# A transformer step's feed-forward by seven block products for eight, its activated rows through DRAM

## The chip, the cores and the metric

One core of a Trainium2 chip runs the whole program. The metric is the device time of one execution in microseconds (us). The engines are PE (matmuls; PEld its weight loads), DVE (VectorE), ACT (ScalarE), POOL (GpSimd) and SP, which here only issues DMAs, in order, each behind the waits written ahead of it.

## The reference, cut to what matters

1024 prompt rows and 64 sample rows of 1024 features go through a mixed layer (sparse attention beside a gated unit), attention over a memory, and a feed-forward; the change is in the last of them and at the end of the second.

```python
def ffn(x, g_pre, w1, w2, g_post):      # x: 1088 rows x 1024, w1: 1024 x 4096, w2: 4096 x 1024
    h = rms_norm(x, g_pre)
    return rms_norm(jnp.square(jax.nn.relu(h @ w1)) @ w2, g_post)
xp = xp + ffn(xp, ...)                  # and the same for the 64 sample rows
```

All inputs are float32. Each product of the feed-forward is made of three: both operands are split into a rounded high part and the rest, and high x high, low x high and high x low are summed.

## The kernel before

The program is a row of stages, each a block in which the five engines run their own lists and meet at the end. The stage ahead of the feed-forward is `memory_attend` (L1859). It leaves the normed input of the feed-forward, transposed, in `c.hth` (high) and `c.htl` (low): 8 tiles of 128 features by 1088 rows. Its SP list also loads the first four tiles of w1 (L1899), POOL splits two of them, and PE already makes blocks 0 and 1 (rows 0 to 767) of the first two up products there (`next_product`, L1688).

`feed_forward` (L2128) goes in 16 steps of two tiles of 128 of the 4096 hidden features. A step's `up` makes the two tiles by `gemm_features` (L182): 8 feature tiles x 3 products x 3 blocks of rows (384, 384, 320 columns), 72 matmuls for one tile. ACT takes the result out of PSUM through a ReLU, DVE squares it, ACT and DVE split it (`f_fh`, `f_fl`). `down` of the step before multiplies the split rows by two tiles of w2, 512 columns at a time: 96 matmuls for the prompt rows and 8 for the sample rows, and DVE adds each 128 x 512 result to `f_y` in SBUF (L2296). PE goes up(s), down(s - 1), up(s + 1), so that it never waits for the splitting between.

Weights come through the ring `c.w`: two raw slots of 128 x 1024 filled by SP (L145), ACT writes the high part (`split_hi`, L153), POOL the low part (`split_lo`, L159); the next load into a raw slot waits for both parts of the tile that was there (L140). At the end the `Epilogue` (L1531) works through nine tiles of rows: ACT squares (L1596), POOL makes the reciprocal root (L1603, L1605), DVE scales and adds the residual (L1619, L1628), SP stores.

## Time and profile before

| | |
|---|---|
| three runs, us | 1650.96, 1651.49, 1653.11 (median 1651.49) |
| span of the profiled execution, us | 1647.7 |
| PE busy (share of the span) | 1560.6 us (95%), 8411 matmuls |
| PEld, DVE, ACT, POOL busy | 83%, 54%, 38%, 29% |
| DMA | 108.29 MB, 66 GB/s over the span |
| feed-forward's block begins (its first POOL instruction) | 875.92 us |

Times inside the program are counted from the start of the span. A busy time is the union of an engine's instructions; matmuls overlap, so the time that one takes in a stream is read from the distance between starts, not from the length given for one. An instruction's line can be that of a helper (L190 is inside `gemm_features`). No separate time of the profiled execution is given; its span is 3.8 us under the median of the runs.

### The profile page before, as it was taken

Reading aid. Unit: us, or ns where it says so; the run is one execution under the profiler, and the core shown is the slowest. Engines: PE = TensorE matmul, PEld = TensorE weight load, DVE = VectorE, ACT = ScalarE, POOL = GpSimd, SP = SyncE. Lnnn points to the kernel's source line nnn. Section 1 sums busy time; section 2 is a strip of 40 time slices with the busy share of each in tenths; the row PEclk is TensorE's granted clock in tenths of the full one; section 3 lists DMA queues with packets and bytes.
Section 4 is the critical chain, followed back from the end, with each engine's and each line's share of the span. In section 5 each row is a group of like instructions: output and inputs, shape, how many; then the busy total and the mean of one; then the engine's idle time right before and its main releaser. Section 6 shows DMA issues by size and latency. Waiting matters only on the chain. (4 is left out here: it accounts for less than half of the span.)

```text
span 1647.7 us, 23104 instructions
## 1 busy us (share of the span) xinstructions
PE 1560.6 (95%) x8411; PEld 1359.8 (83%) x8411; DVE 896.7 (54%) x1517; ACT 621.7 (38%) x1283; POOL 474.1 (29%) x328
## 2 busy tenths in 40 slices
PE   5988999999799989999899999999999999999997
PEld 4965999878566668898678888999888999988886
DVE  6248999998556565416474344333444333444436
ACT  6356576963667742326343121211212121111121
POOL 5223111128766342110224111221211222112133
PEclk9999999999899999999999999999999999999999
DMA  6212311121111044230432101111110111111106
GB/s 210 73 65 63 85 52 39 52 67 52 53 31 31 14 141 140 64 115 14 146 123 85 50 26 51 51 43 46 38 50 26 51 51 38 51 38 40 37 29 196
DMA packets 88199, 108.29 MB, mean 66 GB/s; under 512 B 6080, under 2 KB 65216, under 8 KB 88128
## 3 DMA queue, kind: packets, MB, share of 16 engines
q1 hardware_dynamic: 88128, 107.35, 21.0%
q8 instruction: 44, 0.72, 0.2%
q14 instruction: 27, 0.22, 0.0%
HBM read 88.05 MB, written 19.28 MB: 65 GB/s over the span
## 5 line engine op out<-in xcount | busy, mean ns | idle before, releaser
L159 POOL TENSOR_TENSOR w_lo_ring<-w_raw_ring,w_hi_ring 128x1024 fp32r<-128x1024 f32 (+1 forms) x97 | 235.4, 2435 | 771.4 <-ACT w_hi_ring L153 770.8
L2296 DVE TENSOR_TENSOR f_y<-f_y,ps 128x512 f32<-128x512 f32 x252 | 172.9, 686 | 210.6 <-PE ps L2381 210.6
L190 PE MATMUL ps<-hth,w_hi_ring 128*128 128x320 f32 (+3 forms) x1144 | 265.0, 331 | 6.1 <-POOL w_lo_ring L159 3.0
L190 PE MATMUL ps<-hth,w_lo_ring 128*128 128x320 f32 (+3 forms) x1144 | 264.4, 331 | 0.0
L190 PE MATMUL ps<-htl,w_hi_ring 128*128 128x320 f32 (+3 forms) x1144 | 263.9, 330 | 0.0
L2381 PE MATMUL ps<-w_hi_ring,f_fh 128*128 128x512 f32 x576 | 225.5, 395 | 4.3 <-DVE f_y L2296 2.7
L2381 PE MATMUL ps<-w_lo_ring,f_fh 128*128 128x512 f32 (+1 forms) x576 | 219.5, 390 | 0.0
L190 PEld LDWEIGHTS ps<-hth,w_hi_ring 128*128 128x128 f32 (+1 forms) x1144 | 197.9, 188 | 9.4 <-issue 7.5
L2381 PE MATMUL ps<-w_hi_ring,f_fl 128*128 128x512 f32 x512 | 199.6, 390 | 0.0
L190 PEld LDWEIGHTS ps<-hth,w_lo_ring 128*128 128x128 f32 (+1 forms) x1144 | 197.9, 188 | 0.7
L190 PEld LDWEIGHTS ps<-htl,w_hi_ring 128*128 128x128 f32 (+1 forms) x1144 | 197.4, 187 | 0.6
L153 ACT ACTIVATE w_hi_ring<-w_raw_ring 128x1024 fp32r<-128x1024 f32 (+1 forms) x91 | 94.5, 1054 | 240.4 <-PE ps L2381 225.7
L2280 DVE TENSOR_TENSOR f_sq<-f_relu 128x384 f32<-128x384 f32 (+1 forms) x96 | 62.1, 677 | 191.9 <-ACT f_relu L2241 191.8
L2241 ACT ACTIVATE f_relu<-ps 128x768 f32<-128x768 f32 x64 | 36.5, 623 | 281.0 <-PE ps L190 280.9
L2381 PEld LDWEIGHTS ps<-w_hi_ring,f_fh 128*128 128x128 f32 x576 | 108.1, 188 | 38.2 <-DVE f_y L2296 13.3
L2381 PEld LDWEIGHTS ps<-w_lo_ring,f_fh 128*128 128x128 f32 (+1 forms) x576 | 104.7, 182 | 24.0
L1083 DVE TENSOR_SCALAR_CACHE_REDUCE p_junk<-mask,p_cand 128x512 uint8<-128x512 f32 (+3 forms) x132 | 117.0, 943 | 12.3 <-DVE p_bits L1107 12.0
L2381 PEld LDWEIGHTS ps<-w_hi_ring,f_fl 128*128 128x128 f32 x512 | 96.1, 188 | 19.2
L1412 DVE CUSTOM_DVE_ANT_0 h_s<-ps,mask 128x128 f32<-128x128 f32 (+8 forms) x72 | 52.2, 725 | 58.7 <-PE ps L1437 58.2
L2287 DVE TENSOR_TENSOR f_fl<-f_sq,f_fh 128x384 fp32r<-128x384 f32 (+1 forms) x96 | 64.8, 704 | 21.8 <-ACT f_fh L2250 21.8
L886 ACT ACTIVATE p_act_junk<-mask,p_neg_t 128x384 int8<-128x384 int16 (+5 forms) x96 | 73.3, 772 | 7.2 <-DVE mask L1120 7.2
L2250 ACT ACTIVATE f_fh<-f_sq 128x1088 fp32r<-128x1088 f32 x32 | 35.7, 1115 | 80.7 <-DVE f_sq L2280 80.7
(260 smaller groups left out, 2563.0 us busy)
## 6 DMA issues: line engine op xcount, KB each, us to landing
w_raw_ring<-in_w SPq DMA_DIRECT2D x64, 512.0 KB, 3.8
w_raw_ring<-in_w_in SPq DMA_DIRECT2D x24, 512.0 KB, 3.8
n_xin<-in_x_prompt SPq DMA_DIRECT2D x8, 512.0 KB, 5.7
w_raw_ring<-in_w_o SPq DMA_DIRECT2D x8, 512.0 KB, 4.0
oe_x<-in_x_prompt SPq DMA_DIRECT2D x8, 512.0 KB, 4.7
x<-oe_new SPq DMA_DIRECT2D x8, 512.0 KB, 5.2
me_x<-x SPq DMA_DIRECT2D x8, 512.0 KB, 4.1
x<-me_new SPq DMA_DIRECT2D x8, 512.0 KB, 5.0
```

The source lines that it names most:

```text
L153: act.activation(self.hi[:, slot, 0:width], self.raw[:, g % 2, 0:width], ACT.Copy).then_inc(self.hi_done, 1)
L159: pool.tensor_tensor(self.lo[:, slot, 0:width], self.raw[:, g % 2, 0:width], self.hi[:, slot, 0:width].bitcast(F32), ALU.subtract).then_in ...
L190: last = pe.matmul(c.ps[0:width, bank + b, 0:size], part[:, slot, k * width:(k + 1) * width], x[:, k, o:o + size], start=(k == 0 and n == ...
L886: act.activation(act_junk[0:r, j % 2, 0:n], act_scores(j, low), ACT.Sign, bias=neg_t[0:r, now, j:j + 1], accum_out=sums[0:r, j:j + 1]).the ...
L1083: dve.tensor_scalar(junk[0:P, j % 2, 0:LIM[t]], score(t), cand[:, j:j + 1].bitcast(F32), None, op, ALU.add, accum_out=count[:, j:j + 1]).t ...
L1412: dve.tensor_tensor_reduce(out=s.rearrange("p (b n) -> p b n", b=n), in0=ps[0:r, 2 * (g % 2):2 * (g % 2) + n, 0:LIM[i] // n], in1=c.mask[0 ...
L2241: act.activation(dst, src, ACT.Relu).then_inc(relu_done, 1)
L2250: act.activation(fh[:, s % 2, j, 0:T], sq[:, :], ACT.Copy).then_inc(f_hi, 1)
L2280: dve.tensor_tensor(sq[:, n], relu[:, n], relu[:, n], ALU.mult).then_inc(sq_done, 1)
L2287: dve.tensor_tensor(out, sq[:, n], fh[:, s % 2, j, n].bitcast(F32), ALU.subtract).then_inc(f_lo, 1)
L2296: dve.tensor_tensor(out, out, ps[:, u % 2, :], ALU.add).then_inc(y_added, 1)
L2381: last = pe.matmul(dst, x, w, start=(start and i == 0), stop=(stop and i == len(mms) - 1))
```

## The change

The feed-forward's two matrices are cut into 2 x 2 blocks, and both products are made by Strassen's scheme in Winograd's form: seven products of half size in each dimension in place of eight, with sums of blocks ahead of and behind them.

Up: the normed input, features x rows, is cut in four quarters (512 features x 544 rows, all 1088 rows), w1 in four (512 x 2048). Four sums t1 to t4 of the input's quarters are made once by DVE, t1's first two steps at the end of `memory_attend`, and split. A step s = 0 to 15 takes tile s of the first half of w1's columns and tile s of the second half. Step 0 is made plainly, as before. From step 1 on POOL makes four sums of the two tiles' halves, ACT and POOL split seven operands, and PE makes seven products (`up(s, i)`), each of 24 matmuls of 272 columns (4 feature tiles x 3 x 2). The products stand in four pairs of PSUM banks; ACT and DVE add them up to the four blocks C11, C12, C21, C22, with ReLU and square, into `hq`. DVE then makes the four sums (D3, D1, D2, D4) that the down product needs, and SP stores the prompt rows' seven operands of the step (A11, S2, A12, S3, S1, A22, S4; 128 x 512 each) in DRAM, `c.hd`. The sample rows stay in SBUF (`hs`).

Down: all of w2 is loaded into SBUF as four quarters, where the input and the sums stood. Seven products i, each over 16 tiles j, make 112 rounds q: SP loads one stored operand tile into one of four raw slots, ACT and DVE split it, DVE makes the sum of w2's quarters where one is needed (two subtractions for i = 1, one for i = 3, 4, 5), ACT and POOL split that, and PE makes 12 matmuls of 512 columns, summed in PSUM over the 16 tiles. Results leave PSUM once for a product. The sample rows' product (`side`) is made in plain float32, in 64 matmuls of 512 columns with 64 columns of weights, two halves into different partitions of one bank. The epilogue takes five tiles between the last rounds and four after them.

Semaphores of the first two stages are given back by one clear on POOL in `memory_attend`. The core of the diff (what it removes is printed above):

```diff
-def memory_attend(c, m, w, rooms):
+def memory_attend(c, m, w, rooms, t1_room):
...
+    c.t1r, c.t_raw = t1_room.put("f_t1r", [P, 4, HALF_T]), sem("f_t_raw")
...
-                c.w.load(sync, 8 + n, by_features(c.w1[0])[n])
+                c.w.load(sync, 8 + n, up_tiles(c)[n])
...
+            dve.wait_ge(e.lo_done, NT)
+            dve.tensor_tensor(c.t1r[:], quarter(c.hth, 0, 1).bitcast(F32), quarter(c.hth, 0, 0).bitcast(F32), ALU.subtract).then_inc(c.t_raw, 1)
+            dve.wait_ge(c.t_raw, 1)
+            dve.tensor_tensor(c.t1r[:], c.t1r[:], quarter(c.htl, 0, 1).bitcast(F32), ALU.add).then_inc(c.t_raw, 1)
...
-def feed_forward(c, m):
+FOLD = DFF // P // 2
+HALF_T = T // 2
+BLOCK_T = HALF_T // 2
+HALF_D = D // 2
+HALF_P = SEQ // 2
+
+def quarter(x, d, t):
+    return x[:, 4 * d:4 * d + 4, HALF_T * t:HALF_T * t + HALF_T]
+
+def up_tiles(c):
+    w1 = c.w1[0].rearrange("(k p) n -> p k n", p=P)
+    return [w1[:, :, f * P:(f + 1) * P] for s in range(FOLD) for f in (s, FOLD + s)]
...
+def feed_forward(c, low_at, h_at, ring_at):
...
+            def load_up(s):
+                sync.wait_ge(op_lo, op_at(s, 0))
+                for n in (2 * s, 2 * s + 1):
+                    sync.dma_start(c.w.raw[:, w1_raw(n), :].rearrange("p (k n) -> p k n", k=KD), up_tiles(c)[n]).then_inc(c.w.loaded[w1_raw(n)], 16)
...
+            def store_first(s):
+                if s:
+                    sync.wait_ge(c11_sq, s)
+                else:
+                    sync.wait_ge(plain_sq, 1)
+                store(s, "A11", hq[:, 0, 0:HALF_P])
+            def store_rest(s):
+                sync.wait_ge(mix_done, mix_at(s, "D3"))
+                store(s, "S3", mixed[:, 2, :])
+                if s:
+                    sync.wait_ge(mix_done, mix_at(s, "R21"))
+                else:
+                    sync.wait_ge(plain_sq, 2)
+                store(s, "A12", hq[:, 1, 0:HALF_P])
+                store(s, "A22", hq[:, 1, HALF_P:SEQ])
+                sync.wait_ge(mix_done, mix_at(s, "D1"))
+                store(s, "S1", mixed[:, 0, :])
+                sync.wait_ge(mix_done, mix_at(s, "D2"))
+                store(s, "S2", mixed[:, 1, :])
+                sync.wait_ge(mix_done, mix_at(s, "D4"))
+                store(s, "S4", mixed[:, 3, :])
...
+            def load_h(q):
+                i, j = q // NJ, q % NJ
+                if q >= 4:
+                    sync.wait_ge(h_lo, q - 3)
+                else:
+                    sync.wait_ge(op_lo, UP)
+                sync.wait_ge(h_out[H_OPS[i]], 16 * (j + 1))
+                sync.dma_start(raw[:, q % 4, :], h_at_dram(H_OPS[i], j)).then_inc(h_in[q % 4], 16)
...
+            store_first(0)
+            store_rest(0)
+            for s in range(1, FOLD):
+                if s >= 2:
+                    store_rest(s - 1)
+                    load_up(s)
+                if s == FOLD - 1:
+                    sync.wait_ge(op_used, op_at(s, 0) + 1)
+                    for b in range(2):
+                        load_w2("11", b)
+                        load_w2("12", b)
+                    for q in range(4):
+                        load_h(q)
+                store_first(s)
+            sync.wait_ge(op_used, op_at(FOLD - 1, 2) + 1)
+            for b in range(2, 4):
+                load_w2("11", b)
+                load_w2("12", b)
+            store_rest(FOLD - 1)
+            for q in range(4, DOWN):
+                ...
+                load_h(q)
...
+                def low(i):
+                    o = op_at(s, i)
+                    pool.wait_ge(op_hi, o + 1)
+                    pool.tensor_tensor(op_l[:, slot_of(o), :], op_raw(s, i), op_h[:, slot_of(o), :].bitcast(F32), ALU.subtract).then_inc(op_lo, 1)
+                low(0)
+                base = 4 * (s - 1)
+                w1_loaded(pool, 2 * s)
+                w1_loaded(pool, 2 * s + 1)
+                if s > 1:
+                    wait_slot(pool, op_at(s, 5))
+                pool.tensor_tensor(s1_raw(s), raw[:, 2 * w1_raw(2 * s + 1), :], raw[:, 2 * w1_raw(2 * s + 1) + 1, :], ALU.add).then_inc(op_sum, 1)
+                pool.wait_ge(op_sum, base + 1)
+                pool.tensor_tensor(op_raw(s, 3), s1_raw(s), raw[:, 2 * w1_raw(2 * s), :], ALU.subtract).then_inc(op_sum, 1)
+                pool.wait_ge(op_sum, base + 2)
+                pool.tensor_tensor(op_raw(s, 1), raw[:, 2 * w1_raw(2 * s) + 1, :], op_raw(s, 3), ALU.subtract).then_inc(op_sum, 1)
+                if s == 1:
+                    for i in (1, 2, 3):
+                        low(i)
+                wait_slot(pool, op_at(s, 4))
+                pool.tensor_tensor(op_raw(s, 4), raw[:, 2 * w1_raw(2 * s), :], raw[:, 2 * w1_raw(2 * s + 1), :], ALU.subtract).then_inc(op_sum, 1)
+                if s > 1:
+                    for i in (1, 2, 3):
+                        low(i)
+                for i in (4, 5, 6):
+                    low(i)
...
+            for q in range(DOWN):
+                o = q_op(q) + 1
+                pool.wait_ge(op_hi, o + 1)
+                pool.tensor_tensor(op_l[:, slot_of(o), :], w2_raw(q // NJ, q % NJ), op_h[:, slot_of(o), :].bitcast(F32), ALU.subtract).then_inc(op_lo, 1)
...
+            def first_copy(s):
+                act.wait_ge(op_used, op_at(s, 0) + 1)
+                if s > 1:
+                    act.wait_ge(mix_done, mix_at(s - 1, "V"))
+                act.activation(split2(first[:]), room(s, "A"), ACT.Copy).then_inc(first_done, 1)
+            def c11(s):
+                act.wait_ge(op_used, op_at(s, 2) + 1)
+                act.wait_ge(h_out["A11"], 16 * s)
+                act.wait_ge(mix_done, mix_at(s - 1, "D4"))
+                act.activation(split2(hq[:, 0, 0:HALF_T]), room(s, "A"), ACT.Relu).then_inc(c11_relu, 1)
+                act.wait_ge(c11_relu, s)
+                act.activation(hq[:, 0, 0:HALF_T], hq[:, 0, 0:HALF_T], ACT.Square).then_inc(c11_sq, 1)
...
+            for i in range(4):
+                high(1, i)
+            plain(0)
+            plain(1)
+            t_high(2)
+            t_high(1)
+            for i in range(4, 7):
+                high(1, i)
+            first_copy(1)
+            t_high(3)
+            c11(1)
+            t_high(4)
+            for s in range(2, FOLD):
+                for i in range(7):
+                    high(s, i)
+                first_copy(s)
+                c11(s)
...
+            def mix_first(s):
+                dve.wait_ge(first_done, s)
+                leave(s, 3, early[:], first[:])
+                dve.wait_ge(mix_done, mix_at(s, "V"))
+                if s == 1:
+                    dve.wait_ge(op_lo, op_at(1, 5) + 1)
+                leave(s, 1, late3[:], early[:])
+                dve.wait_ge(mix_done, mix_at(s, "W3"))
+                leave(s, 4, early[:], early[:])
+            def mix_middle(s):
+                dve.wait_ge(mix_done, mix_at(s, "U3"))
+                dve.wait_ge(h_out["A22"], 16 * s)
+                leave(s, 5, hq[:, 1, HALF_T:T], early[:])
+                leave(s, 5, hq[:, 0, HALF_T:T], late3[:])
+                square(s, "C22", hq[:, 1, HALF_T:T])
+                square(s, "C12", hq[:, 0, HALF_T:T])
+                dve.wait_ge(mix_done, mix_at(s, "R12"))
+                dve.wait_ge(c11_sq, s)
+                combine(s, "D3")
+            def mix_last(s):
+                dve.wait_ge(h_out["A12"], 16 * s)
+                leave(s, 6, hq[:, 1, 0:HALF_T], early[:])
+                square(s, "C21", hq[:, 1, 0:HALF_T])
+                dve.wait_ge(mix_done, mix_at(s, "R21"))
+                combine(s, "D1")
+                combine(s, "D2")
+                combine(s, "D4")
...
+            t_sum(2, t1r, t1r[:], quarter(c.htl, 0, 0).bitcast(F32))
+            t_sum(3, t2r, quarter(c.hth, 1, 1).bitcast(F32), t1r[:])
+            t_sum(4, t2r, t2r[:], quarter(c.htl, 1, 1).bitcast(F32), ALU.add)
+            t_sum(5, t3r, t2r[:], quarter(c.hth, 0, 0).bitcast(F32))
+            t_sum(5, t4r, quarter(c.hth, 1, 0).bitcast(F32), t2r[:])
+            t_low(t2l, t2r, t2h, 1)
+            t_sum(6, t3r, t3r[:], quarter(c.htl, 0, 0).bitcast(F32))
+            t_low(t1l, t1r, t1h, 2)
+            t_low(t3l, t3r, t3h, 3)
+            t_sum(7, t4r, t4r[:], quarter(c.htl, 1, 0).bitcast(F32), ALU.add)
+            dve.wait_ge(plain_sq, 2)
+            for name in PLAIN_MIX:
+                combine(0, name)
+            t_low(t4l, t4r, t4h, 4)
+            for s in range(1, FOLD - 1):
+                mix_first(s)
+                mix_middle(s)
+                mix_last(s)
...
+            def h_low(q):
+                o = q_op(q)
+                dve.wait_ge(op_hi, o + 1)
+                dve.tensor_tensor(op_l[:, slot_of(o), :], raw[:, q % 4, :], op_h[:, slot_of(o), :].bitcast(F32), ALU.subtract).then_inc(h_lo, 1)
...
+            def w2_combine(q):
+                i, j = q // NJ, q % NJ
+                if i == 1:
+                    dve.wait_ge(w2_in[j // 4], W2_LOADS["22"])
+                    dve.wait_ge(side_mm, 1 + j // 8)
+                    dve.tensor_tensor(w12[:, j, :], w12[:, j, :], w11[:, j, :], ALU.subtract).then_inc(w2_sum, 1)
+                    dve.wait_ge(w2_sum, 2 * j + 1)
+                    dve.tensor_tensor(w12[:, j, :], w22[:, j, :], w12[:, j, :], ALU.subtract).then_inc(w2_sum, 1)
+                elif i in W2_SUMS:
+                    o = q_op(q) + 1
+                    wait_slot(dve, o)
+                    dve.wait_ge(w2_sum, w2_sums(1, NJ - 1))
+                    a, b = {3: (w12, w11), 4: (w22, w12), 5: (w21, w12)}[i]
+                    dve.tensor_tensor(op_r[:, slot_of(o), :], a[:, j, :], b[:, j, :], ALU.subtract).then_inc(w2_sum, 1)
...
+                pe.wait_ge(op_lo, o + 1)
+                out = room(s, X_OF[i])
+                xh, xl = X[i]
+                for k in range(4):
+                    n = slice(k * P, (k + 1) * P)
+                    for q, (w, x) in enumerate(((op_h, xh), (op_h, xl), (op_l, xh))):
+                        for b in range(2):
+                            last = pe.matmul(out[:, b, :], w[:, slot_of(o), n], x[:, k, BLOCK_T * b:BLOCK_T * b + BLOCK_T],
+                                             start=(i != 2 and k == 0 and q == 0), stop=(k == 3 and q == 2), skip_group_check=(i == 2))
+                last.then_inc(op_used, 1)
...
+            def side(files):
+                for f in files:
+                    for half in range(2):
+                        w = ((w11, w12), (w21, w22))[f // FOLD][half]
+                        last = pe.matmul(ps[DEC * half:DEC * half + DEC, SIDE_BANK, :], hs[:, f, :], w[:, f % FOLD, :], start=(f % FOLD == 0), stop=(f % FOLD == FOLD - 1))
+                last.then_inc(side_mm, 1)
...
+                o = q_op(NJ * i + j)
+                n = slice(t * P, t * P + P)
+                hh, hl, wh, wl = op_h[:, slot_of(o), n], op_l[:, slot_of(o), n], op_h[:, slot_of(o + 1), :], op_l[:, slot_of(o + 1), :]
+                for x, (a, b) in enumerate(((hh, wh), (hl, wh), (hh, wl))):
+                    last = pe.matmul(ps[:, 4 * (i % 2) + t, :], a, b, start=(i not in (2, 6) and j == 0 and x == 0), stop=(j == NJ - 1 and x == 2),
+                                     skip_group_check=(i in (2, 6)))
                 return last
...
+            for j in range(2):
+                c.w.wait(pe, j)
+                gemm_features(c, pe, j, 2 + 3 * j, blocks=(2, )).then_inc(plain_done, 1)
+            for s in range(1, FOLD):
+                for i in range(7):
+                    up(s, i)
+            pe.wait_ge(mix_done, mix_at(FOLD - 1, "U3"))
...
```

`SUM_OF`, `op_raw` and `slot_of` place the operands: eight slots of 128 x 512 for each of the high, low and raw parts, used round by round. `high(s, i)` is ACT's copy of an operand into its high part, behind the tile's DMA or the POOL sum.

## Rows read from the trace of the kernel before

**Rows 1.** PE, PEld, DVE, ACT, POOL busy; PEclk; DMA share; GB/s

```profile
900.00:1000.00 100.00, 99.61 (x518) 89.65 (x518) 41.03 (x67) 19.54 (x24) 20.20 (x9) 1.00 0.16 47
...
885.00:890.00 5.00, 3.63 (x15) 3.64 (x16) 4.90 (x5) 0.50 (x1) 3.79 (x2) 0.75 0.36 112
```

**Rows 2.** Timeline: start, length, engine, line: the block, the end; last the chain of waits

```profile
871.96 0.69 DVE L1658 TENSOR_TENSOR htl<-ps,hth 128x512 fp32r<-128x512 f32 x1 [2.60 <-ACT hth L1654]
...
875.92 7.79 POOL L2225 MEMSET f_y<- 128x9216 f32 x1 [12.79 <-POOLq L1887]
...
1637.08 0.39 PE L2381 MATMUL ps<-w_lo_ring,f_fh 128*128 128x512 f32 x1
...
1643.33 1.23 DVE fe_new L1628
```

**Rows 3.** Timeline of PE, matmuls of 512, 320 and 384 columns in a stream

```profile
1212.12 0.39 PE L2381 MATMUL ps<-w_hi_ring,f_fl 128*128 128x512 f32 x1
...
1214.39 0.39 PE L2381 MATMUL ps<-w_lo_ring,f_fh 128*128 128x512 f32 x1
...
880.14 0.31 PE L190 MATMUL ps<-hth,w_hi_ring 128*128 128x320 f32 x1
...
883.07 0.31 PE L190 MATMUL ps<-hth,w_lo_ring 128*128 128x320 f32 x1
```

**Rows 4.** Timeline of PE after a wait, 384, 384 and 320 columns by turns

```profile
886.37 0.75 PE L190 MATMUL ps<-hth,w_hi_ring 128*128 128x384 f32 x3 [2.98 <-POOL w_lo_ring L159]
...
888.32 1.11 PE L190 MATMUL ps<-hth,w_hi_ring 128*128 128x384 f32 x3
...
889.23 1.11 PE L190 MATMUL ps<-htl,w_hi_ring 128*128 128x384 f32 x3
...
890.99 0.65 PE L190 MATMUL ps<-hth,w_hi_ring 128*128 128x384 f32 x3
```

**Rows 5.** PE, float32 of 256 columns: timeline, last one line's lengths in ns

```profile
733.11 1.89 PE L2051 MATMUL ps<-m_k,m_q 128*128 128x256 f32 x8
...
503.58 1.08 PE L1510 MATMUL ps<-h_pt,h_v 128*64 128x256 f32 x8
...
L2051 PE MATMUL ps<-m_k,m_q x72: 379/379/631, 733.1 to 785.7; 128*128 128x256 f32 x64, 128*64 128x256 f32 x8
```

**Rows 6.** One line's instructions: count, shortest/median/longest ns

```profile
L2296 DVE TENSOR_TENSOR f_y<-f_y,ps x252: 673/687/690, 913.7 to 1564.5; 128x512 f32<-128x512 f32 x126
...
L1628 DVE TENSOR_TENSOR fe_new<-fe_new,fe_x x9: 1216/1224/1226, 1603.8 to 1643.3; 128x1024 f32<-128x1024 f32 x8, 64x1024 f32<-64x1024 f32 x1
...
L1619 DVE SCALAR_TENSOR_TENSOR fe_new<-f_y,fe_rs,fe_g x9: 1272/1279/1285, 1602.5 to 1642.0; 128x1024 f32<-128x1024 f32 x8, 64x1024 f32<-64x1024 f32 x1
...
L159 POOL TENSOR_TENSOR w_lo_ring<-w_raw_ring,w_hi_ring x97: 1436/2408/3527, 13.7 to 1590.7; 128x1024 fp32r<-128x1024 f32 x96, 128x576 fp32r<-128x576 f32 x1
...
L153 ACT ACTIVATE w_hi_ring<-w_raw_ring x91: 685/1061/1080, 12.6 to 1589.5; 128x1024 fp32r<-128x1024 f32 x90, 128x576 fp32r<-128x576 f32 x1
...
L145 SPq DMA_DIRECT2D w_raw_ring<-in_w x64: 333/357/399, 738.0 to 1570.5; - x64
...
L1582 SPq DMA_DIRECT2D x<-me_new x9: 320/432/585, 809.7 to 861.0; - x9
```

**Rows 7.** Timeline: DVE and POOL on two SBUF inputs at one time

```profile
883.35 5.71 DVE L2287 TENSOR_TENSOR f_fl<-f_sq,f_fh 128x384 fp32r<-128x384 f32 x3 [1.18 <-ACT f_fh L2250]
...
883.67 5.12 POOL L159 TENSOR_TENSOR w_lo_ring<-w_raw_ring,w_hi_ring 128x1024 fp32r<-128x1024 f32 x2
...
889.31 1.43 DVE L2280 TENSOR_TENSOR f_sq<-f_relu 128x384 f32<-128x384 f32 x3
```

**Rows 8.** DMA issues (KB each, median us to landing); GB/s in 2.5 us slices

```profile
w_raw_ring<-in_w SPq DMA_DIRECT2D x64, 512.0 KB, 3.8
...
o_vp<-p_stage SPq DMA_DIRECT2D x8, 256.0 KB, 2.0
...
GB/s 0 0 0 210 0 0 0 0 0 0 0 0 75 230 115 0 0 62 147 0 0 0 149 61 0 0 0 0 0 0 0 21 212 187 0 0 0 210 0 0
```

More of the change, by code:

```diff
@@ L21 @@
 from contextlib import ExitStack
+import functools
 F32 = mybir.dt.float32
@@ L1910, in _ @@
         def _(pool):
+            numbers = [s.num for s in c.passing]
+            assert numbers == list(range(numbers[0], numbers[-1] + 1))
+            pool.sem_clear(range(numbers[0], numbers[-1] + 1))
             for n in range(AHEAD, 8):
@@ L2214, in _ @@
+            for p in range(sum(q + 4 < DOWN for q in END_AT), NT):
+                if p + 2 < NT:
+                    e.load(sync, p + 2)
+                e.store(sync, p)
             e.all_stored(sync)
@@ L2229, in _ @@
-            for t in range(NT + 1):
-                e.pool_step(pool, t)
+            for s in range(1, FOLD):
[24 more added lines that the diff above has]
+                    low(i)
@@ new lines, in _, with y_end @@
+            for q in range(3, DOWN):
+                i, j = q // NJ, q % NJ
+                if j == 3 and i - 1 in (1, 3, 4, 5):
+                    y_leave(i - 1)
+                    if i == 5:
+                        side_leave()
+                w2_combine(q)
+                h_low(q)
+                if q in END_AT:
+                    e.dve_step(dve, END_AT[q])
+            def y_end(x):
+                dve.wait_ge(end_mm, x + 1)
+                dve.tensor_tensor(y0[:, 1, x, :], y0[:, 1, x, :], ps[:, x, :], ALU.add).then_inc(dve_left, 1)
@@ L2423 @@
+            for j in range(NJ - 4, NJ):
+                down_ready(LAST, j)
+            for t in range(4):
+                for j in range(NJ - 4, NJ):
+                    last = down(LAST, j, t)
+                last.then_inc(end_mm, 1)
+    c.w.end(2 * FOLD)
 _INS = ["x_prompt", "x_sample", "cache_attn_k", "cache_attn_v", "cache_idx_k", "cache_mem_k", "cache_mem_v", "mem_prompt",
```

547 lines of the change are left out of this document (332 added, 215 removed).

## The prediction

> **What bounds the kernel now.** I read the busy time by stretch first: in the feed-forward PE is busy 99.6 of 100 us and no other engine over 42 [rows 1], so the stage is PE's stream of matmuls and nothing waits long. The stage lasts from its block's start at 875.9 to the last matmul at 1637.1, fed until 1637.5: 761.6 us. What follows is the last tile's epilogue and its store, 10.2 us to the end of the span [rows 2]. So the question is what the new stream of matmuls takes, and whether PE still finds its operands ready. The runs' median lies 3.8 us over the span; the sum is made in the span's time and 3.8 added.
>
> **Matmuls, alone.** Ten starts of 512 columns are 2.27 us apart, so one takes 0.227; twenty of 320 take 2.93, 0.1465 each [rows 3]. The line through both is 0.0125 us and 0.419 ns a column, and 272 columns come to 0.1265. No row has 272. Below, 0.1245 would be by columns alone (272/320 of 0.1465); above, 0.1465 if something other than columns sets the pace at 320. I take the line, since the shorter of its two rows shows no step. Step 0: 2 tiles x 24 x 0.1465 = 7.0. Up: 15 steps x 168 x 0.1265 = 318.8, 21.25 a step and 3.04 a product. Down: 112 rounds x 12 x 0.227 = 305.1, 2.72 a round. Side: float32 of 256 columns, eight in 1.89 with 0.38 for the last one's length, is 0.216 each, that is two cycles a column at 2.4 GHz; with 64 columns of weights, two halves into different partitions, eight took 1.08, so that a pair costs 0.200 [rows 5]. 512 columns: 0.43 a pair, 32 pairs 13.8. If the halves don't run side by side, 27.5. Total 644.7: the matmuls alone are 116.9 shorter than before.
>
> By the Trainium skill (FP8 and Floating Point Precision, TensorE Precision Notes) true float32 takes four passes through the array. The rows show two cycles a column. By the page the side product would take 27.5 rather than 13.8, and the sum would be 13.7 higher.
>
> **Up, a step's start.** The tiles of w1 for step s are now issued in SP's list behind `store_rest(s - 1)`. The last wait there is for D4 of step s - 1, and D4 needs product 6 of that step. There are only the two raw slots, and all seven operands of step s come from them. So from the last matmul of a step (time 0) PE stands until a whole chain has run:
> - DVE. From product 5 on, C22, C12, R22, R12 and D3 are queued: PSUM adds of 544 columns 0.72 (512 took 0.687), squares 0.78 (a 1024 of that form took 1.28), D3 0.69 (1024 took 1.22, 512 by its slope) [rows 6], 3.7 in all beside product 6's 3.04. Then C21, R21, D1, D2, D4: 3.57. With 0.05 to 0.1 at each of eight dependent steps D4 is there at 4.7.
> - SP: the store of S4 0.43, then two loads at 0.36 [rows 6]. The first is issued at 5.15. Queued behind the wait are only these loads; who waits for them is every engine.
> - DMA: 512 KB of w1 lands after 3.8 [rows 8], at 8.95. The second is behind it: at the 210 to 230 GB/s that such loads show [rows 8], 2.3 more, 11.25. If both overlap freely, 9.3; if five stores of 256 KB (2.0 each alone) are still ahead, 12 to 14.
> - ACT's high part 0.63 and POOL's low part 1.28 (576 and 1024 columns took 0.685 and 1.061 on ACT, 1.436 and 2.408 on POOL) [rows 6]: product 0 starts at 11.0.
> - Product 1 needs S2, POOL's third sum, and its low part stands behind the fourth: five POOL instructions of 1.33 with their semaphores from 11.25, so 17.9. Product 0 lies inside that wait even at half the clock.
> - Products 1 to 6: 18.2, and their operands come faster (1.33) than PE takes them (3.04).
>
> After 3.0 us without work PE's clock fell shortly into the next run: 1088 columns took 0.91 in place of 0.50, the 1.2 GHz level, from about 887.8 to 891.0 [rows 4], granted clock 0.75 in that stretch [rows 1]. That cost 1.5. Here I put 1.0 a step, as most of the low time falls on product 0, which is hidden; the ends are 0 and 2.4 (all of product 1 at 0.227).
>
> 17.9 + 0.1 + 18.2 + 1.0 = 37.2 a step, of which 21.25 are matmuls: 15.95 idle or slow. Steps 2 to 15: 14 x 37.2 = 520.8. The bounds of a step: 34.8 (both loads together, DVE not late, full clock) and 42 (stores ahead, low clock longer).
>
> The Trainium skill (TensorE: Matmul & The Clock Gate, HAM oscillation) describes a loop whose PE waits for a DMA in each turn and says that every burst then starts at the low clock. The rows agree that a wait is followed by the low level, 0.75 granted. By the page product 1 would start low in all 14 steps, 2.4 each for 1.0; it is the third rival's first part.
>
> **Up, step 1.** The two sums in the memory stage stand on DVE behind the last low part, which ends at 872.65 [rows 2]. A sum of 128 x 2176 is 2.42 by the slope of rows 6, so 877.5: the block that ended at 875.9 ends 1.7 later. Then DVE has eleven more such sums and splits (26.6), four of them behind ACT. POOL works at the same time on two SBUF inputs, and so does DVE: there, three DVE instructions that take 1.43 alone took 5.71 beside two POOL ones of 2.5 [rows 7], one waiting for the other. Each POOL instruction (eleven, 1.28) then lies in series with a DVE one. Alone the chain to t4's low part would end 36 us after the block's start, with step 1 at 40; taking turns it ends near 51, and product 6, which also needs V behind it on DVE, at 52 to 55. I take 52 for steps 0 and 1 (bounds 40 and 60). DVE's late start adds 1.5 to step 2.
>
> **Down.** A round has 2.72. ACT's two copies take 1.26, a 256 KB load needs 96 GB/s against 210 seen, and the raw slots run four rounds ahead: hidden, and if that cover went, PE would wait the difference in each of 112. DVE and POOL share SBUF: for i = 1, 3 x 0.69 + 1.28 = 3.35, so 16 x 0.63 = 10 over PE; for i = 3, 4, 5, 1.38 + 1.28 = 2.66, at the edge: 4 for hand-overs (0 to 12). PSUM leaves with ACT and DVE behind the next product's first rounds: nothing. At the start, C21 of step 15 stands behind two more low parts on DVE, 1.7 late for the third of round 0's four row tiles. The semaphore clear on POOL costs nothing: POOL is idle there.
>
> **End.** The last four tiles follow each other 2.72 apart on PE, 3.2 apart on DVE (0.69 + 1.28 + 1.22): two tiles late, then ACT, POOL, DVE and store as now. 11.0.
>
> **Sum.** 875.9 + 1.7 + 52 + 520.8 + 1.5 + 1.7 + 305.1 + 13.8 + 14 + 11.0 = 1797.5; with 3.8, 1801. Of 117 us won in matmuls 14 x 15.95 = 223 are given back by the starts of steps and some 40 by step 1 and the shared port.
>
> **Rivals.**
> - The short chain: loads land together, DVE is not late, POOL and DVE don't hinder each other. 14 x 2.4 + 12 + 14 less: 1742. For it: a load alone lands in 3.8. Against it: the stores in the same queue and rows 7.
> - The long chain: product 1 low in every step (+20), or 272 columns at 0.1465 (2520 x 0.02 = +50), or stores ahead of the loads (+3 a step, +42). One or two of them: 1820 to 1890, as one number 1850. For it: five stores within 3 us ahead of the loads.
> - Faster: the loads of w1 run ahead of the sums. If operands were ready when a step ends, 14 x 15.95 would go: 1578. It decides at 10.7 us a step less (150/14), a wait of 5.3. Against it: D4 in SP's order, and DMA, ACT and POOL alone are 3.8 + 0.63 + 1.28 = 5.7.
> - The seven products don't run seven eighths of the columns: a count of matmuls in the new trace would show it; nothing speaks for it.
>
> **How the numbers follow.** Forecast 0.60, with its own range 1755 to 1850; short chain 0.16; long chain 0.19; faster 0.04; the last one or no change 0.01. The range 1735 to 1875 leaves out the faster case and the ends of the two others. A change under 0.2% can't be told from none here. Faster 0.04, same 0.01, slower 0.95.
>
> **What would show it.** In the changed kernel: 14 PE waits of about 11 us, released by POOL's low part, a second one of 0 to 3 within each step; SP's loads of w1 directly behind the store of S4; PE busy near 60% between 930 and 1450 and over 95% behind it; granted clock under 1 at every step's start. 272 columns 0.1265 apart. If the step's period is under 26.5, or the w1 loads are issued while PE works, the prediction is wrong.

## The result, and the profile after

| | before | after |
|---|---|---|
| median of the runs, us | 1652.3 (1650.96 to 1653.2, 4 runs) | 1803.43 (1801.98 to 1806.52, 4 runs) |
| span of the profiled execution, us | 1647.7 | 1801.4 |
| PE busy, matmul records | 1560.6 us (95%), 8411 | 1513.5 us (84%), 8579 |

The ratio is 1.092 (95% interval 1.0901 to 1.0939): slower by 151 us, with PE working 47 us less. The forecast was 1801.

What answers to [rows 1], the busy time by stretch of the changed kernel (columns as there): steps 0 and 1, steps 2 to 15, the first of the down stage, its middle, the end.

```profile
880.00:940.00 60.00, 34.55 (x211) 33.49 (x209) 43.89 (x30) 18.18 (x22) 29.37 (x12) 0.79 0.24 79
940.00:1440.00 500.00, 332.28 (x2358) 326.21 (x2358) 124.99 (x203) 82.75 (x147) 195.86 (x157) 0.83 0.28 90
1440.00:1460.00 20.00, 13.44 (x46) 10.58 (x47) 10.20 (x14) 2.19 (x4) 4.61 (x4) 0.83 1.03 378
1460.00:1740.00 280.00, 278.40 (x1230) 215.19 (x1229) 155.47 (x181) 117.36 (x193) 129.74 (x94) 1.00 0.38 116
1740.00:1802.00 62.00, 45.30 (x193) 36.74 (x191) 46.87 (x37) 24.78 (x44) 33.12 (x31) 0.92 0.53 170
...
1086.00:1092.00 6.00, 5.78 (x24) 5.47 (x24) 0.00 (x0) 2.17 (x5) 5.84 (x5) 0.50 0.00 0
1092.00:1112.00 20.00, 18.29 (x144) 18.10 (x144) 6.25 (x10) 2.86 (x6) 6.50 (x6) 1.00 0.04 15
```

Read the second row first: for 500 us no engine is near full, PE has 66%, DVE 25%, POOL 39%. When nothing is busy and the time is long, a chain with waits sets it. Its place is in PE's own waits of that stretch (engine and line, what it waited for, us in total, times, longest):

```profile
PE ps L2757 <- POOL w_lo_ring L2420: 178.9, 28, 12.5
```

28 waits are two for each of 14 steps. The chain of waits over one step's start (start, length, what) shows what is behind POOL:

```profile
1074.87 0.72 DVE f_hq L2590
1075.62 0.73 DVE f_hq L2594
1076.37 0.70 DVE f_mixed L2579
...
1077.17 0.70 DVE f_mixed L2582
...
1077.96 0.69 DVE f_mixed L2585
...
1079.05 0.46 SPq L2328
...
1079.55 6.00 DMA w_raw_ring<-in_w
...
1085.87 1.24 POOL f_op_r L2428
...
1087.18 1.28 POOL f_op_r L2430
...
1088.53 1.27 POOL f_op_r L2432
1089.80 1.24 POOL f_op_r L2437
1091.04 1.24 POOL w_lo_ring L2420
...
1092.42 0.62 PE ps L2757 x3
```

Every piece but the last is no matmul. C21 and its square R21 on DVE, D1, D2, D4, then SP issues the loads of w1, the second of which lands 6.0 later, then POOL's four sums and the low part of operand 1. Product 0 lies inside (next row, timeline of PE), and the chain's end to its next end is a step:

```profile
1086.02 0.79 PE L2757 MATMUL ps<-hth,w_hi_ring 128*128 128x272 f32 x2 [11.55 <-POOL w_lo_ring L2420]
1092.42 0.49 PE L2757 MATMUL ps<-hth,w_hi_ring 128*128 128x272 f32 x2 [0.63 <-POOL w_lo_ring L2420]
```

Product 1 of the step before started at 1056.17, 36.25 earlier. Step 1's last matmuls end at 928.5 and the down stage starts at 1438.35: 509.9 for 14 steps, 36.4 each, against 21.25 of matmuls by the forecast's price.

What answers to [rows 3], timeline of PE in a stream; pairs of 272 columns start 0.25 apart, so one takes some 0.125 (0.126 over products 1 to 6 of a step, 143 starts in 18.01):

```profile
1101.54 0.41 PE L2757 MATMUL ps<-f_t3h,w_hi_ring 128*128 128x272 f32 x2
1101.79 0.41 PE L2757 MATMUL ps<-f_t3l,w_hi_ring 128*128 128x272 f32 x2
```

And to [rows 8], the DMA issues (count, KB each, median us to landing); it was 3.8 there:

```profile
w_raw_ring<-in_w SPq DMA_DIRECT2D x32, 512.0 KB, 5.4
```

### The profile page after: what moved, and what is told of

Same layout as the page of the kernel before. It is cut to its first block, busy times and chain, and to the rows that moved or that the text cites. A ratio compares the mean times of both kernels' runs of the same rounds, so it can differ in the third digit from the quotient of the medians.

```text
span 1801.4 us, 23315 instructions
## 1 busy us (share of the span) xinstructions
PE 1513.5 (84%) x8579; PEld 1309.2 (73%) x8579; DVE 954.6 (53%) x1479; ACT 723.2 (40%) x1517; POOL 693.8 (39%) x542
## 4 chain that ended last, share of the span: by engine, by line
PE 27%; DVE 8%; POOL 7%; DMA 6%; issue 2%; ACT 1%; SPq 1%; DVEq 0%; POOLq 0%; ACTq 0%
PE ps L2780 15%; PE ps L2757 11%; DMA w_raw_ring<-in_w 5%; DVE f_hq L2590 2%; POOL w_lo_ring L2420 2%; PE ps L2766 2%; DVE f_hq L2594 1%; POOL f_op_r L2430 1%; POOL f_op_r L2432 1%; DMA w_raw_ring<-hd 1%; POOL f_op_r L2437 1%; POOL f_op_r L2428 1%; DVE f_mixed L2582 1%; DVE f_mixed L2579 1%; DVE f_mixed L2585 1%
## 5 line engine op out<-in xcount | busy, mean ns | idle before, releaser
L2757 PE MATMUL ps<-hth,w_hi_ring 128*128 128x272 f32 x360 | 91.6, 342 | 188.0 <-POOL w_lo_ring L2420 184.3
L2780 PE MATMUL ps<-w_hi_ring 128*128 128x512 f32 x448 | 177.0, 395 | 13.9 <-DVE w_lo_ring L2654 5.6
L2780 PE MATMUL ps<-w_hi_ring,w_lo_ring 128*128 128x512 f32 x448 | 175.8, 392 | 0.0
L2780 PE MATMUL ps<-w_lo_ring,w_hi_ring 128*128 128x512 f32 x448 | 175.8, 392 | 0.0
L160 POOL TENSOR_TENSOR w_lo_ring<-w_raw_ring,w_hi_ring 128x1024 fp32r<-128x1024 f32 (+1 forms) x35 | 85.5, 2445 | 212.8 <-ACT w_hi_ring L154 212.3
L2463 ACT ACTIVATE w_hi_ring<-w_raw_ring 128x512 fp32r<-128x512 f32 x45 | 27.9, 619 | 285.5 <-DMA w_raw_ring<-in_w 279.6
L2522 ACT ACTIVATE w_hi_ring<-w_raw_ring 128x512 fp32r<-128x512 f32 x112 | 70.5, 629 | 157.0 <-PE ps L2780 120.0
L2446 POOL TENSOR_TENSOR w_lo_ring<-f_w,w_hi_ring 128x512 fp32r<-128x512 f32 x64 | 92.9, 1459 | 103.4 <-ACT w_hi_ring L2528 103.3
L191 PE MATMUL ps<-hth,w_hi_ring 128*128 128x384 f32 (+4 forms) x424 | 107.3, 339 | 4.5 <-PEq L1896 2.4
L191 PE MATMUL ps<-htl,w_hi_ring 128*128 128x384 f32 (+4 forms) x424 | 105.7, 335 | 0.0
L191 PE MATMUL ps<-hth,w_lo_ring 128*128 128x384 f32 (+4 forms) x424 | 105.6, 335 | 0.0
```

Source lines behind the costliest of these rows:

```text
L160: pool.tensor_tensor(self.lo[:, slot, 0:width], self.raw[:, g % 2, 0:width], self.hi[:, slot, 0:width].bitcast(F32), ALU.subtract).then_in ...
L191: last = pe.matmul(c.ps[0:width, bank + b, 0:size], part[:, slot, k * width:(k + 1) * width], x[:, k, o:o + size], start=(k == 0 and n == ...
L2446: pool.tensor_tensor(op_l[:, slot_of(o), :], w2_raw(q // NJ, q % NJ), op_h[:, slot_of(o), :].bitcast(F32), ALU.subtract).then_inc(op_lo, 1)
L2463: act.activation(op_h[:, slot_of(o), :], op_raw(s, i), ACT.Copy).then_inc(op_hi, 1)
L2522: act.activation(op_h[:, slot_of(o), :], raw[:, q % 4, :], ACT.Copy).then_inc(op_hi, 1)
L2757: last = pe.matmul(out[:, b, :], w[:, slot_of(o), n], x[:, k, BLOCK_T * b:BLOCK_T * b + BLOCK_T], start=(i != 2 and k == 0 and q == 0), st ...
```

## The experiments

Two series. The first goes from the changed kernel: it moves the loads, to tell apart what the 14 waits hang on, and it tests two terms of the sum. The second takes away, from the best of the first, what then waits.

The stages ahead of the feed-forward, which no edit touches, end up to 5.5 us apart from run to run. So beside each median stands the length from the block's first sum on DVE to the end of the span, from the one profiled execution. That is one execution, up to 2.4 us off its kernel's median: the profiled one of loads_first took 1618.45, 2.1 over it, and every difference against loads_first contains that. Where the two columns differ by a few us, neither is read closer.

| kernel | median, us | block's first sum at | from there to the end | against |
|---|---|---|---|---|
| changed kernel | 1803.43 | 878.83 | 922.6 | |
| loads_first | 1616.3 | 878.89 | 737.8 | -184.8, changed kernel |
| loads_after_A22 | 1779.98 | 877.67 | 898.2 | -24.4, changed kernel |
| stores_behind | 1790.55 | 879.76 | 909.5 | -13.1, changed kernel |
| side_eighth | 1782.72 | 883.13 | 899.7 | -22.9, changed kernel |
| step1_pool_small | 1798.94 | 881.70 | 916.1 | -6.5, changed kernel |
| loads_split | 1605.44 | 879.57 | 722.2 | -15.6, loads_first |
| down_start | 1606.99 | 880.32 | 724.7 | -13.1, loads_first |
| end_spread | 1618.22 | 881.23 | 735.8 | -2.0, loads_first |
| step1_order | 1614.88 | 881.64 | 732.0 | -5.8, loads_first |
| all_four | 1590.51 | 878.15 | 709.2 | -28.6, loads_first |
| three | 1589.38 | 879.84 | 707.7 | -30.1, loads_first |

**loads_first.** The loads stand ahead of all stores of a step:

```diff
                 if s >= 2:
                     store_rest(s - 1)
-                    load_up(s)
+                if s < FOLD - 1:
+                    load_up(s + 1)
...
                 store_first(s)
```

> The two loads of w1 for step s + 1 stand in SP's list ahead of every store of step s, so they wait for the low parts of step s (both raw slots read) and no longer for D4. Theory (the step's start is one serial chain from D4 over SP, DMA, ACT and POOL to product 1): the chain lies beside the matmuls, the period falls from 36.2 to 21.5 to 23 us, 14 steps give back about 190, 1803 becomes 1605 to 1625. Rival A (POOL and DVE taking turns is the real limit: eleven POOL instructions of 1.35, ten us of DVE and a load of 6 in series): period 28 to 31, 1690 to 1730. Rival B (the gain is lost behind it, the down stage's start waits for the weights of w2 in any case): period near 22 but the time above 1650.

1616.3 us, ratio to the kernel before 0.9788 (0.9771 to 0.9804): the order of two entries in SP's list was worth 187 us, and the seven products now are faster than the eight, by 2%. The chain of waits over one step of it:

```profile
1011.54 0.38 SPq L2328
1011.97 5.38 DMA w_raw_ring<-in_w
1017.68 1.26 POOL f_op_r L2429
1019.01 1.30 POOL f_op_r L2431
1020.38 1.75 POOL f_op_r L2433
1022.13 1.73 POOL f_op_r L2438
1023.86 9.77 POOL w_lo_ring L2421 x6
1033.65 0.38 SPq L2328
```

D4 is gone from it. The next load comes 22.1 behind the first, and from 995.62 to 1218.57, ten steps, it is 22.30 a step: above PE's 21.25, because the loop of the raw slots (loads 5.4 to 6.1, four sums and six low parts on POOL 15.9) is just longer. Rival A (28 to 31) and rival B fall.

**loads_after_A22.** The loads between the stores of A22 and S1, ahead of the waits for D1, D2 and D4:

```diff
                 store(s, "A22", hq[:, 1, HALF_P:SEQ])
+                if 1 <= s < FOLD - 1:
+                    load_up(s + 1)
                 sync.wait_ge(mix_done, mix_at(s, "D1"))
...
-                    load_up(s)
```

> The loads of w1 stand behind the stores of A12 and A22, ahead of the waits for D1, D2 and D4: they are issued about 1.7 us earlier in each of 14 steps (3.05 behind the last matmul for 4.75). Theory (serial chain, a microsecond in SP is a microsecond in the period): period 34.5, 1779 (1772 to 1786). Rival A (POOL's and DVE's turns set the period): no change, 1803.

1779.98 (1777.63 to 1780.95), 23.4 less than the changed kernel. Product 1 starts 34.5 apart. The chain is serial: 1.7 us in SP's list came back 14 times.

**stores_behind.** The loads wait for D4 as before, but the stores come behind them:

```diff
                 store(s, "S3", mixed[:, 2, :])
+                if 1 <= s < FOLD - 1:
+                    sync.wait_ge(mix_done, mix_at(s, "D4"))
+                    load_up(s + 1)
                 ...
-                    load_up(s)
```

> The loads of w1 still wait for D4, but the stores of A12, A22, S1, S2 and S4 are issued behind them and no longer ahead. If the five stores of 256 KB ahead in the same queue make the loads land late (5.4 us in the median here, 3.8 where a load is alone): 0.4 earlier issue and some 2 of landing, 2.4 a step, 1769 (1760 to 1780). If the queue doesn't matter: only the issue, 0.4 a step, 1797.

1790.55 (1789.96 to 1791.65): 12.9 less, 0.9 a step, between the two. The loads' median landing:

```profile
w_raw_ring<-in_w SPq DMA_DIRECT2D x32, 512.0 KB, 4.4
```

for 5.4. That median lies between two kinds, a pair's first load and its second: the first took 4.2 for 4.8, the second 5.4 for 5.9 (medians of 14). The stores ahead in the queue cost a pair some 0.6, not two.

**side_eighth.** 56 of 64 side matmuls left out:

```diff
-    SIDE_AFTER = {(0, 6): range(0, 8), (0, 13): range(8, 16), (4, 12): range(16, 32)}
+    SIDE_AFTER = {(0, 6): (0,), (0, 13): (15,), (4, 12): (16, 31)}
```

> 56 of the 64 matmuls of the sample rows' down product are left out (4 of 32 tiles remain). Four passes a column (two records of 0.22 for each matmul, 0.87 for a pair of halves): 28 pairs, 24.4 less, 1779. Two cycles a column, as the prediction had it: 28 x 0.43 = 12 less, 1791. If PE waits for operands there anyway, less than 12.

1782.72 (1782.32 to 1784.5): 20.7 less, 22.9 from the block's start, near 24.4 and far from 12. One line's instructions in the changed kernel and in this one:

```profile
L2766 PE MATMUL ps<-f_w,f_hs x128: 592/592/643, 1467.4 to 1685.6; 128*64 128x512 f32 x128
```

```profile
L2766 PE MATMUL ps<-f_w,f_hs x16: 592/592/643, 1472.7 to 1666.9; 128*64 128x512 f32 x16
```

The program writes 64 and 8. Each float32 matmul is two records.

**step1_pool_small.** The changed kernel with POOL's eleven instructions of step 1 cut to 8 columns:

```diff
+                w = slice(0, 8 if s == 1 else HALF_D)
...
-pool.tensor_tensor(op_l[:, slot_of(o), :], op_raw(s, i), op_h[:, slot_of(o), :].bitcast(F32), ALU.subtract)
+pool.tensor_tensor(op_l[:, slot_of(o), w], op_raw(s, i)[:, w], op_h[:, slot_of(o), w].bitcast(F32), ALU.subtract)
...
```

> The changed kernel, with POOL's eleven instructions of step 1 cut to 8 of 512 columns (four sums, seven low parts: step 1's sums and low parts are left out, ACT and PE take other data of the same size in their place). Theory (POOL and DVE take turns at SBUF): DVE's seven sums that take 3.4 to 3.5 fall to 2.42, the value of the one beside no POOL instruction, some 7 us; step 1 ends near 919 in place of 928.5 (the forecast's alone case, 40 us behind the block's start) and the time is 1794 (1791 to 1796). Rival (DVE's sums are slow by themselves there, or by ACT's or PE's reads): they stay at 3.4, only the wait for POOL ahead of product 1 goes and DVE's chain still ends at 921, 1801 to 1803.

1798.94 (1797.71 to 1799.47): 4.5 less, not 9. From the block's start, step 2 begins 9.4 earlier (53.0 for 62.4), as expected; 6.5 of it is left at the end, since the steps behind took 36.45 for 36.36 and the down stage's start a little more. Timeline of DVE and POOL at one place, first the changed kernel, then this one:

```profile
884.70 3.41 DVE L2565 TENSOR_TENSOR f_t2r<-f_t2r,htl 128x2176 f32<-128x2176 f32 x1
...
885.90 3.35 POOL L2430 TENSOR_TENSOR f_op_r<-f_late,w_raw_ring 128x512 f32<-128x512 f32 x1
...
897.25 1.28 POOL L2420 TENSOR_TENSOR w_lo_ring<-f_op_r,w_hi_ring 128x512 fp32r<-128x512 f32 x1
```

```profile
886.66 2.43 DVE L2567 TENSOR_TENSOR f_t2r<-f_t2r,htl 128x2176 f32<-128x2176 f32 x1
...
886.77 2.38 POOL L2434 TENSOR_TENSOR f_op_r<-w_raw_ring,f_op_r 128x8 f32<-128x8 f32 x1
...
893.91 0.20 POOL L2422 TENSOR_TENSOR w_lo_ring<-f_op_r,w_hi_ring 128x8 fp32r<-128x8 f32 x1
```

All DVE sums are back at 2.42 to 2.47. And a POOL instruction of 8 columns, 0.20 alone, takes 2.38 beside a DVE sum: it stands until that is done. The rival falls, and the turns are shown; the time expected (1791 to 1796) was too low by 3 to 8.

**The second series** stands on loads_first. Each edit takes away one wait that its trace names.

loads_split issues the first tile's load of a step by itself, behind the low part of operand 2 of the step before (of operand 4 in step 1):

```diff
-                sync.wait_ge(op_lo, op_at(s, 0))
-                for n in (2 * s, 2 * s + 1):
+                sync.wait_ge(op_lo, op_at(s, 0) if h else op_at(s - 1, 2 if s > 2 else 4) + 1)
+                for n in (2 * s + h, ):
...
                 store(s, "A22", hq[:, 1, HALF_P:SEQ])
+                if s < FOLD - 2:
+                    load_up(s + 2, 0)
```

> On top of loads_first (1616, period 22.4): the load of a step's first tile is issued behind the low part of operand 2 of the step before and no longer with the second tile's, behind operand 6. In loads_first the loop is POOL's: four sums and six low parts 15.9, SP 0.4, both loads 5.4 to 6.1. Theory (POOL's loop is the period, 22.4): only the second tile's load is left in it, alone some 4, so 20.5, under the 21.25 of PE; the period becomes 21.3 to 21.7 and the time 1602 to 1606. Rival (POOL and DVE in each other's way: POOL's instructions stretch as they come closer together): period stays 22.4, 1616.

1605.44 (ratio 0.9725, 0.9705 to 0.9745), as the theory had it. The chain of waits of its up steps is PE alone for more than ten steps, the first matmuls of them at the low clock; in eleven steps running, product 6 starts 21.10 behind product 6 of the step before:

```profile
936.06 227.86 PE ps L2760 x1800
```

down_start issues w2's first quarter's first half before D1 of step 14, the first four stored operands ahead of the second quarter, and spreads the rest:

```diff
+                if s == FOLD - 2:
+                    sync.wait_ge(op_used, op_at(FOLD - 1, 0) + 1)
+                    load_w2("11", 0)
+                    load_w2("11", 1)
                 sync.wait_ge(mix_done, mix_at(s, "D1"))
...
-                    for b in range(2):
-                        load_w2("11", b)
-                        load_w2("12", b)
                     for q in range(4):
                         load_h(q)
+                    for b in range(2):
+                        load_w2("12", b)
...
-            h_low(1)
-            h_low(2)
             mix_last(s)
```

> On top of loads_first: w2's first quarter's two loads are issued before D1 of step 14 is waited for, the first four stored operands are loaded ahead of the second quarter, w2's later loads are spread between the rounds, and DVE's low parts of rounds 1 and 2 stand behind the PSUM sum of product 6. Theory (DVE stood 8.8 us in front of C22 because the low part of round 0 waited for a transfer of 12.9 us behind 4 MB of w2, and rounds 4 on waited for one of 7.8): 12 to 17 less, 1600 to 1604. Rival (DVE's own queue behind product 5 is the wait): at most 4 less, 1612. Second rival (DMA is simply full there, 383 GB/s): the wait moves to rounds 8 to 16, 1616.

1606.99 (0.9738, 0.9714 to 0.9762): 9.3 less, under the 12 to 17 expected, and 13.1 from the block's start. DVE's low part of round 0, in loads_first and here:

```profile
1248.51 0.69 DVE L2655 TENSOR_TENSOR w_lo_ring<-w_raw_ring,w_hi_ring 128x512 fp32r<-128x512 f32 x1 [8.78 <-ACT w_hi_ring L2523]
```

```profile
1240.18 0.69 DVE L2661 TENSOR_TENSOR w_lo_ring<-w_raw_ring,w_hi_ring 128x512 fp32r<-128x512 f32 x1 [0.48 <-ACT w_hi_ring L2526]
```

PE's waits for DVE's sums at the start fall from 9.7 to 2.0. Both rivals fall: DVE has the same work, with two low parts moved, and the transfers moved did not come back as a wait.

end_spread puts POOL's part of an end tile one round, DVE's two, SP's three behind:

```diff
-                if q in END_AT:
-                    e.dve_step(dve, END_AT[q])
+                if q - 2 in END_AT:
+                    e.dve_step(dve, END_AT[q - 2])
...
```

> On top of loads_first: of the five epilogue tiles between the last rounds, POOL's part stands one round behind ACT's, DVE's two, and SP's loads and stores for them three rounds further on. Theory (in the last rounds SP queues the loads of stored operands behind a store that waits for DVE, DVE waits for POOL and POOL for ACT within one round): PE's waits of 5.6 and 2.3 go, 6 to 10 less, 1606 to 1610. Rival (the work of DVE and POOL, sharing SBUF, is too much for five tiles in ten rounds): the waits come back elsewhere, 1614 to 1617.

1618.22 (0.9798, 0.9781 to 0.9815): nothing by the runs, and 2.0 from the block's start, no more than the trace of loads_first lies over its median; the theory falls. PE's wait of 5.6 is 6.2 now, though SP's loads are no longer behind a store that waits (the wait of 2.3 is none of the end: it stands in the down stage's first rounds). DVE's timeline there has no gap:

```profile
1576.66 2.31 DVE L1627 SCALAR_TENSOR_TENSOR fe_new<-f_y,fe_rs,fe_g 128x1024 f32<-128x1024 f32 x1
1579.01 2.20 DVE L1636 TENSOR_TENSOR fe_new<-fe_new,fe_x 128x1024 f32<-128x1024 f32 x1
1581.13 1.28 DVE L2655 TENSOR_TENSOR w_lo_ring<-w_raw_ring,w_hi_ring 128x512 fp32r<-128x512 f32 x2
1582.33 2.32 DVE L1627 SCALAR_TENSOR_TENSOR fe_new<-f_y,fe_rs,fe_g 128x1024 f32<-128x1024 f32 x1
```

5.67 from tile to tile without a gap, where PE's two rounds are 5.44, and 1.28 and 1.22 [rows 6] have become 2.3 and 2.2 beside POOL. So DVE has too much work there, as the rival had it. But 0.23 lost in two rounds is no wait of 6. The rest is an order that neither theory nor rival named: the last four rounds, 108 to 111, are made one row tile after the other, and PE waits for the operands of all four ahead of the first matmul. In the changed kernel DVE's low part of round 108 was done at 1769.95, PE was done with round 107 at 1772.5, and it stood until the last of these three, round 111's:

```profile
1775.12 2.95 DVE L2654 TENSOR_TENSOR w_lo_ring<-w_raw_ring,w_hi_ring 128x512 fp32r<-128x512 f32 x3
...
1778.32 0.77 PE L2780 MATMUL ps<-w_hi_ring 128*128 128x512 f32 x1 [5.64 <-DVE w_lo_ring L2654]
```

On DVE the sample rows' end tile stands ahead of it. No run changed this order.

step1_order moves ACT's plain tiles and t2's high part ahead of operands 1 to 3 of step 1, and step 2's loads ahead of step 0's stores:

```diff
-            for i in range(4):
-                high(1, i)
+            high(1, 0)
             plain(0)
             plain(1)
             t_high(2)
+            for i in (1, 2, 3):
+                high(1, i)
             t_high(1)
...
             store_first(0)
+            load_up(2)
             store_rest(0)
```

> On top of loads_first: ACT makes both plain tiles and t2's high part ahead of the high parts of operands 1 to 3 of step 1, and the loads of w1 for step 2 are issued ahead of the stores of step 0. Theory (ACT stands 13.3 us behind POOL's sum of operand 3 while DVE waits for t2's high part, and step 2's loads wait for DVE's sums of step 0): DVE's chain 6 us earlier, step 2 starts 10 us earlier, 1606. Rival (DVE and POOL take turns whatever the order, so that step 1 stays as long): only the loads' part, 1611.

1614.88 (0.9775, 0.9757 to 0.9792): 1.4 less by the runs, 5.8 from the block's start, 2.1 of it the trace of loads_first. That is far from the theory's 10 and near the rival's 5 at most. DVE's t2 came earlier, then t3's low part stood 5.3 for ACT, and POOL's low parts, alone before, now took 3.4 beside DVE.

**all_four** has all four edits.

> All four edits on loads_first together (loads_split, down_start, end_spread, step1_order). Theory (four waits at four places, nothing shared): the sum of the four, 12 + 14 + 8 + 10, 44 less than 1616, 1572 (1565 to 1582). Rival (the time that one gives back is taken by the next, above all by DVE and POOL in the up steps): 1585 to 1600.

1590.51 (0.9636, 0.9623 to 0.9649): 26 less than loads_first, not 44. The rival's range holds it, but not its reason. By the medians the four edits alone gave 10.9, 9.3, -1.9 and 1.4, 19.7 in all, so what is missing was missing in each alone, above all at the end and in step 1, and nothing shows that one takes what another gives back. From the block's start it is 28.6 together and 36.5 alone, but in the 36.5 the slow trace of loads_first counts four times.

**three** leaves end_spread out and moves two more of ACT's waits of step 1 (the copy of product 0 and t1's and t3's high parts ahead of operands 4 to 6).

> loads_split, down_start and step1_order on loads_first, without end_spread; in step 1 ACT also makes the copy of product 0 and t1's and t3's high parts ahead of the high parts of operands 4 to 6 (in step1_order DVE stood 5.3 us for t3's high part and PE 6.6 for the copy, both behind ACT's wait for POOL). Theory (these two waits go, DVE's chain ends 5 us earlier; end_spread cost 2): 1590.5 - 5 - 2, 1583 (1579 to 1587). Rival (step 1 is DVE's and POOL's turns, in whatever order; end_spread is worth nothing either way): 1588 to 1592.

1589.38 (0.9627, 0.9612 to 0.9642): the rival. DVE works without a gap from 879.8 to 917.9, nine sums of it at 3.40 to 3.51 beside ten POOL instructions at 2.66 to 3.48: whatever the order, the two take turns. This and all_four, which can't be told apart, beat both kernels, by 62 us the one before and by 214 the changed one.

## Why the prediction was right

The forecast was right in direction, mechanism and total. That the total is so close is luck in part: its terms missed by up to 14, both ways, and the 3.8 added to the span was 2.0 here (1803.43 less 1801.4), which hid half of the 3.9 that the span was short. In the profiled execution's time:

| term | forecast | measured | from |
|---|---|---|---|
| block starts | 877.6 | 878.8 | first sum on DVE |
| steps 0 and 1 | 52 | 49.7 | to 928.5 |
| steps 2 to 15 | 520.8 + 1.5 | 509.9 | to 1438.35 |
| down, matmuls | 305.1 | 305.1 | 112 x 12 x 0.227 |
| side | 13.8 | 27.9 | pieces of 32, 32 and 64 records, 7.02 + 7.02 + 13.88 |
| down, start | 1.7 | 9.8 | 48 matmuls, 10.9, in 20.7 up to 1459.01 |
| DVE and POOL in the down rounds | 14 | 0 | PE 278.4 busy of 280; the 1.6 is one wait for the sample rows' sums |
| end rounds and the rest of down | 0 | 9.8 | 352.6 less the rows above |
| tail | 11.0 | 10.5 | from 1790.9 |
| span | 1797.5 | 1801.4 | |

- **A step's start: the chain was right.** From the last matmul (1074.3): D4 at 4.35 (forecast 4.7), loads issued at 4.75 (5.15), both landed at 11.25 (11.25), product 0 at 11.7 (11.0), product 1 at 18.1 (17.9). loads_after_A22 and loads_first show the cause: each microsecond earlier in SP's list came back, and the waits went with the order.
- **Clock: there, but free.** The granted clock was 0.50 (1.2 GHz) from 1086 to 1092 and 1.00 from 1092 on: all of the low time lies under product 0, which the wait covers, so the 1.0 a step was 0. That is the 0.8 by which a step was shorter than forecast, but for 0.2 of chain. By the Trainium skill (TensorE: Matmul & The Clock Gate, HAM oscillation) a burst after such a wait starts low, and this one did. The forecast took from it that product 1 might start low (it calls that the third rival's first part; it stands in the second, the long chain). The trace shows full clock there in all 14 steps.
- **272 columns** took 0.126, the line gave 0.1265.
- **Side: mis-sized by 14.** The step that failed is the reading of [rows 5]: eight records were taken for eight matmuls. They were four. side_eighth shows the price: a pair of halves costs 0.88, and 512 columns at four cycles are 0.853 at 2.4 GHz. By the Trainium skill (FP8 and Floating Point Precision, TensorE Precision Notes) true float32 takes four passes, and the trace agrees. The halves do run side by side.
- **Step 1: right, with turns.** step1_pool_small took 9.4 away; the forecast's alone case was 12 less than its 52. (Its 1.43 alone, from [rows 7], is of three squares; the three that took 5.71 took 1.36 at 891.92, which changes nothing.)
- **DVE and POOL in the down rounds: 14 forecast, none.** For i = 1 the forecast put them in series, 3.35 a round. The timeline of both engines in such a round:

```profile
1512.60 0.68 DVE L2662 TENSOR_TENSOR f_w<-f_w,f_w 128x512 f32<-128x512 f32 x1
1513.32 1.66 DVE L2664 TENSOR_TENSOR f_w<-f_w,f_w 128x512 f32<-128x512 f32 x1
1514.90 0.68 DVE L2654 TENSOR_TENSOR w_lo_ring<-w_raw_ring,w_hi_ring 128x512 fp32r<-128x512 f32 x1
1515.51 0.68 DVE L2662 TENSOR_TENSOR f_w<-f_w,f_w 128x512 f32<-128x512 f32 x1
...
1512.82 1.61 POOL L2446 TENSOR_TENSOR w_lo_ring<-f_w,w_hi_ring 128x512 fp32r<-128x512 f32 x1 [2.02 <-ACT w_hi_ring L2528]
```

It is 2.91, one pair overlapping in part. That passes PE's 2.72 by 0.19, 3 us in 16 rounds, and operands can run up to four rounds ahead. In round 20 they were there 2.70 before PE came to them, in round 30 still 0.87, and in side_eighth, where almost no side product gives them time, 2.71 and 0.88: the lead took up the excess. The lead, named in the same paragraph for the raw slots, was not set against this term.
- **The down stage's start: 1.7 forecast, 9.8.** The forecast looked at DVE's order and not at what the transfers in front carry: DMA was full (1.03, 378 GB/s) with w2, and the stored operands' loads were queued behind it. Waits of 4.78 for C21 and of 1.91, and 2.8 of low clock, followed:

```profile
1444.65 0.80 PE L2780 MATMUL ps<-w_hi_ring 128*128 128x512 f32 x1 [4.78 <-DVE f_hq L2590]
```

Behind the first stand 2.34 that DVE waited in front of C22 for round 0's operand, whose load landed 8.7 after its issue, and 3.2 of DVE beside POOL's low parts: two squares and D3 took 5.2 there, 2.0 alone. In loads_first the same wait was 8.8 (load 12.9); down_start, which takes it away, is 9.3 faster.
- **End rounds: not forecast.** The forecast named the last four tiles' order and not its price: PE's wait of 5.64 for the operands of four rounds at once, with 1.6 of low clock behind it, is most of the 9.8; DVE, with 5.67 for two rounds of 5.44, comes late with them (end_spread).
- **The faster rival** named its condition: a step less by 10.7 us. loads_first has 14.1 less and is faster; it reached 1616, not 1578, since the raw slots' loop holds it at 22.3 (some 15 us) and the side, the down stage's start and the end were dearer than forecast.

## What to carry to other kernels

Before pricing new arithmetic, write down the order of every queue across one turn of the loop: a load issued behind the last store of a turn makes the turn's start a serial sum of DVE, SP, DMA, ACT and POOL, and no engine looks busy. Count a row's records against the instructions that the program writes before dividing a time by them. Two engines that take turns cost the engine behind them nothing as long as their results are ready some rounds ahead: such a lead swallows a small excess. And where a loop's last turns are made in another order, ask what the first of them waits for: here the operands of four rounds at once.
